# Order of the first weights and token tiles in the two front stages of a hybrid encoder

## The edit

In both fronts the first weight tile is loaded ahead of token tile 0, its high part is copied before anything else on ScalarE, and its low part is subtracted on VectorE instead of GpSimd. The second weight tile's load moves ahead of token tile 6 (it stood behind it), and its high part is copied one step of the loop later, ahead of the high part of tile 4 and no longer ahead of that of tile 3. In the even front ScalarE takes a square root of a constant at the start, so that the table of roots is loaded there.

```diff
@@ even front @@
+        warm = s.sb("warm", [P, 2])
...
+                w_load(0)
                 x_load(0)
                 sp.dma_start(ident[:, :], d["ident"][:, :]).then_inc(const_in, 16)
                 sp.dma_start(gcol[:, :], d["pre_col"][0]).then_inc(const_in, 16)
-                for i in range(1, 4):
-                    x_load(i)
-                w_load(0)
-                for i in range(4, 7):
+                for i in range(1, 6):
                     x_load(i)
                 w_load(1)
-                x_load(7)
+                for i in range(6, 8):
+                    x_load(i)
...
+                pool.memset(warm[:, :], 1.0).then_inc(warm_set, 1)
                 for i in range(NT):
-                    if i == 1:
-                        w_lo(0)
                     if i == 5:
                         w_lo(1)
...
+                act.wait_ge(warm_set, 1)
+                act.activation(warm[:, 1:2], warm[:, 0:1], ACT.Sqrt).then_inc(warm_done, 1)
+                w_hi(0)
                 act.wait_ge(const_in, 32)
                 square(0)
                 for i in range(NT + 2):
...
-                    if i in (1, 5):
-                        w_hi(i // 5)
+                    if i == 6:
+                        w_hi(1)
                     if i >= 2:
                         h_hi(i - 2)
...
+                dve.wait_ge(whi_done, 1)
+                tt(grouped(wlo[0][:, :, :]), by_group(wraw[:, :, :]), grouped(whi[0][:, :, :]).bitcast(F32), ALU.subtract).then_inc(wlo_done, 1)
                 dve.wait_ge(const_in, 32)
                 mean(0)
@@ odd front: the same moves, without the root of a constant @@
+                dve.wait_ge(whi_done, 1)
+                tt(wlo[0][:, :, :], wraw[:, :, :], whi[0][:, :, :].bitcast(F32), ALU.subtract).then_inc(wlo_done, 1)
```

More of the change, by code:

```diff
@@ L204, in even_front @@
         pb = [tq[:, 0:512], tq[:, 512:1024]]
-        const_in, s5_in = s.sem("const_in"), s.sem("s5_in")
+        const_in, s5_in, warm_set, warm_done = (s.sem(x) for x in ("const_in", "s5_in", "warm_set", "warm_done"))
         x_in = [s.sem(f"x_in{u}") for u in range(4)]
@@ L2215, in _ @@
                 sp.dma_start(gcol[:, :], d["pre_col"][1]).then_inc(const_in, 16)
[L2216 to L2219, removed]
+                for i in range(1, 6):
                     x_load(i)
                 w_load(1)
-                for i in range(7, NT):
+                for i in range(6, NT):
                     x_load(i)
```

## What the kernel has to compute

```python
def _rms(x, g):
    xf = x.astype(F32)
    y = xf * lax.rsqrt(jnp.mean(xf * xf, axis=-1, keepdims=True) + EPS)
    return (y * g.astype(F32)).astype(x.dtype)

# each layer: x <- x + RMSNorm_post(mixer(RMSNorm_pre(x)))
u_a, z_a, c_q, c_kv, k_rope, z_b = _split(h @ w_in, EVEN_SPLITS)                         # even layer
u_c, v_c, o_c, z_c, g_c, q_d, k_d, v_d, z_d, lr_d = _split(h @ w_in, ODD_SPLITS)         # odd layer
```

## Baseline

| | us |
|---|---|
| median of 3 runs (lowest to highest) | 3597.59 (3594.78 to 3600.36) |
| the profiled execution | 3594.78 |
| its span | 3593.2 |
| TensorE matmuls busy | 3433.5 (96%) |
| VectorE busy | 1628.4 (45%) |
| ScalarE busy | 1425.9 (40%) |
| GpSimd busy | 690.8 (19%) |

### Its profile

One profiled execution on the slowest core, in us unless ns is written; L12 is line 12 of the kernel. 1 busy time (PEld: TensorE's weight loads), 2 busy tenths in 40 slices (PEclk: granted clock), 3 DMA queues, 4 the chain that ended last, 5 costly groups with the idle time before them and its releaser, 6 DMA issues. The chain is left out here.

```text
span 3593.2 us, 44826 instructions
## 1 busy us (share of the span) xinstructions
PE 3433.5 (96%) x16726; PEld 2783.1 (77%) x16726; DVE 1628.4 (45%) x3011; ACT 1425.9 (40%) x2491; POOL 690.8 (19%) x495
## 2 busy tenths in 40 slices
PE   7999999979899999899799999999999989997998
PEld 5788888867688888788587878788888857775887
DVE  4899999436565656411403232222323314444311
ACT  4233332143276666400325545455562234443200
POOL 4122122120210110032321111111102122221231
PEclk9999999999899999999899999999999999998999
DMA  4333332276411211542323232323223443323532
GB/s 125 88 89 88 98 98 83 76 225 200 155 44 37 55 43 40 169 129 82 105 81 103 90 109 72 119 75 113 72 84 123 164 150 91 106 85 99 177 100 65
DMA packets 436742, 368.80 MB, mean 103 GB/s; under 512 B 73721, under 2 KB 373113, under 8 KB 436529
## 3 DMA queue, kind: packets, MB, share of 16 engines
q1 hardware_dynamic: 351088, 271.55, 26.2%
q10 hardware_dynamic: 85440, 94.39, 7.5%
HBM read 238.11 MB, written 127.75 MB: 102 GB/s over the span
## 5 line engine op out<-in xcount | busy, mean ns | idle before, releaser
L2690 PE MATMUL of_ring<-of_hhi,of_whi 128*128 128x512 f32 x1368 | 552.2, 404 | 2.3 <-POOL of_hlo L2272 1.3
L2692 PE MATMUL of_ring<-of_hhi,of_wlo 128*128 128x512 f32 x1368 | 536.3, 392 | 0.0
L2691 PE MATMUL of_ring<-of_hlo,of_whi 128*128 128x512 f32 x1368 | 534.6, 391 | 0.0
L2263 POOL TENSOR_TENSOR of_wlo<-of_wraw,of_whi 128x1024 fp32r<-128x1024 f32 x57 | 143.4, 2516 | 932.1 <-ACT of_whi L2296 932.1
L2690 PEld LDWEIGHTS of_ring<-of_hhi,of_whi 128*128 128x128 f32 x1368 | 257.9, 189 | 68.0 <-issue 15.4
L781 PE MATMUL ef_ring<-ef_hhi,ef_whi 128*128 128x512 f32 x744 | 298.4, 401 | 3.7 <-POOL ef_hlo L340 2.5
L2692 PEld LDWEIGHTS of_ring<-of_hhi,of_wlo 128*128 128x128 f32 x1368 | 257.8, 188 | 55.7
L2342 ACT ACTIVATE of_stage<-of_ring 128x512 f32<-128x512 f32 x219 | 127.2, 596 | 433.1 <-PE of_ring L2692 432.2
L2691 PEld LDWEIGHTS of_ring<-of_hlo,of_whi 128*128 128x128 f32 x1368 | 258.3, 189 | 49.5
L783 PE MATMUL ef_ring<-ef_hhi,ef_wlo 128*128 128x512 f32 x744 | 291.0, 391 | 0.0
L782 PE MATMUL ef_ring<-ef_hlo,ef_whi 128*128 128x512 f32 x744 | 290.3, 390 | 0.0
(11 more groups left out here) (401 smaller groups left out, 7455.7 us busy)
## 6 DMA issues: line engine op xcount, KB each, us to landing
of_wraw<-o_w_in SPq DMA_DIRECT2D x56, 512.0 KB, 3.9
ef_wraw<-e_w_in SPq DMA_DIRECT2D x29, 512.0 KB, 4.2
s_tmo<-of_stage ACTq DMA_DIRECT2D x48, 256.0 KB, 2.3
eo_raw<-s_yt SPq DMA_DIRECT2D x18, 512.0 KB, 5.5
oo_raw<-s_yt SPq DMA_DIRECT2D x18, 512.0 KB, 5.1
eo_raw<-e_w_out SPq DMA_DIRECT2D x16, 512.0 KB, 5.4
oo_raw<-o_w_out SPq DMA_DIRECT2D x16, 512.0 KB, 5.2
s_uc<-ef_stage ACTq DMA_DIRECT2D x24, 256.0 KB, 2.6
```

Source lines behind the costliest of these rows:

```text
L2263: pool.tensor_tensor(wlo[k % 2][:, :, :], wraw[:, :, :], whi[k % 2][:, :, :].bitcast(F32), ALU.subtract).then_inc(wlo_done, 1)
L2690: pe.matmul(out, ah, hhi[:, f, tc], start=(f == 0), stop=False)
L2691: pe.matmul(out, ah, hlo[:, f, tc], start=False, stop=False)
L2692: mm = pe.matmul(out, al, hhi[:, f, tc], start=False, stop=(f == KT - 1))
```

## Forecast, written ahead of the run

TensorE, busy for 96% of the span, was taken to set the time, with gains only from its gaps; 4.4 us (even front) plus 1.3 us (odd front) made 5.7 us, giving 3592 us, range 3587 to 3597 us.

## On the chip

About level: a run takes 0.23% less time than it did.

The changed kernel takes 3590.31 us (median of 15 runs, 3587.95 to 3595.75) against 3598.89 us for the kernel before (15 runs, 3594.78 to 3601.91): a ratio of 0.9977, 95% interval 0.9969 to 0.9985. It is 8.6 us or 0.23% faster; the interval, 5.4 to 11.2 us, excludes no change and includes 0.2%.

A forecast was written before the change was run, and what follows sets the result against it.

The forecast's parts named there:

- the two openings: Starts of the even and odd front stages, where TensorE waits for tile 3's low part from GpSimd; only place for gain.
- 4.4 + 1.3 = 5.7 us: Predicted net gain: 4.4 us at the even front's opening plus 1.3 us at the odd front's.
- its likeliest class: Whole kernel: time within 0.2% of before, chance 0.68; faster by over 0.2% had 0.28, slower 0.04.
- what goes: GpSimd before tile 3: first weight subtraction and idle time removed, at most 5.5 us even front, 3.8 us odd.
- what is taken back: Both openings: delay from the weight load ahead of token tile 0, 1 us even front, some 2.5 us odd.
- The step: Subtracting 1 us (even front) and some 2.5 us (odd) for the 512 KB weight load ahead of token tile 0.
- The odd front's spacing of tile 1: ScalarE's 2.21 us wait for tile 1, from which the odd front's delay of some 2.5 us was estimated.
- a hidden part of a delay: Even front: ScalarE's single early table load hides part of the weight load's delay, leaving 1 us taken back.
- the second conversion's idle time: GpSimd's idle time before tile 3's low part, claimed to go: 2.14 us even front, 1.02 us odd.
- the gain would reach the end: After the openings TensorE runs without a hole depending on the change, so all 5.7 us reach the kernel's end.
- The way to a slower kernel: Both fronts: later token tiles become the limit, 2.5 us lost in each, nothing recovered: 3602.5 us; slower had chance 0.04.

## Looking back

### Why the prediction was right, and where its sum was not

**The place.** The forecast was 3592 us, in a range of 3587 to 3597; 3590.31 us was measured. It said that the gain can come only from the two openings, where the first projection waits for GpSimd's low part of token tile 3. That holds, and it is the main cause of the result: the first projection starts 5.22 us earlier in the even front and 3.39 us earlier in the odd one, counted from that stage's first load, 8.61 us together, and the median fell by 8.58 us (interval 5.4 to 11.2). That the two agree so closely is in part chance: in the two profiled executions the lead of the changed kernel moved between 3.4 and 7.3 us after the even front. The forecast was 4.4 + 1.3 = 5.7 us, two thirds of the measured gain, and its likeliest class (within 0.2%) was missed narrowly: 0.23%. (5.5 less 1.0 is 4.5; the 4.4 is a slip of no weight.) That it came so near is luck too, as two errors worked against each other: what goes was put 2.8 us too high, and what is taken back was wrong by 5.6 us the other way in these traces.

**The gross gain was too high.** Removing the first weights' subtraction from GpSimd's chain (3.32 and 2.81 us) and its idle time before tile 3 (2.14 and 1.02 us) was to give up to 5.5 and 3.8 us. From tile 0's low part to the first projection the chain fell from 15.34 to 11.40 us (33.81 - 18.47; 28.59 - 17.19) and from 13.76 to 11.22 us: 3.94 and 2.54 us. GpSimd, now faster than its tokens, idles 0.97 + 0.34 us and 0.79 + 0.17 us between tiles 0 and 3, which accounts for most of the difference.

**The sum failed at what was taken back.** 1.0 us in the even front and 2.5 us in the odd one were subtracted because the first weights' load (512 KB) stands ahead of token tile 0. Measured is no delay at all: tile 0's low part starts 1.28 us earlier in the even front, and 0.85 us earlier, counted from the stage's first load, in the odd one. The step looked at the queue of loads and not at ScalarE's order. In the kernel before, ScalarE waited 2.20 and 1.51 us for the first weights and then converted them (1.96 and 1.06 us) ahead of tile 0's high part; the weights came last among the first loads, so that wait was part of the tokens' path. With the weights first, both fall into time in which ScalarE has nothing else to do. By itself this makes up for the load ahead of the tokens and no more. In the even front, without the early load of the table of roots, tile 0's low part starts at 18.40 us, as before (18.47); the 1.28 us come with that load. In the odd front it starts 13.77 to 14.32 us after the stage's first load in five kernels with the new order and 13.55 to 14.97 us in three with the old, so the 0.85 us are within the spread. The odd front's spacing of tile 1 was no measure of a load either: ScalarE waited 2.21 us for it before, and not at all after, with the weights ahead of it.

**The early table was worth more than a hidden part of a delay.** The prediction let the early table load of the even front hide part of the 1 us. With the root of a constant, which brings the table in early, left out of the changed kernel, the first projection of the even front starts at 30.48 us instead of 28.59, and tile 0's low part at 18.40 us instead of 17.19. Some 1.9 of the 5.2 us need it; the traces show 1.2 of them at tile 0, and the rest is within the spread of such marks (up to 0.8 us).

**What the two halves do.** With the first weights moved alone (and the early table) the kernel took 3595.49 us against 3600.00 and its two first projections started 2.89 and 1.44 us earlier than before; with the second weights loaded ahead of token tile 6 and converted later, and nothing else changed, they started 0.60 and 0.51 us later, and GpSimd's idle time before tile 3 grew (2.78 and 2.62 us); with all of it they started 5.22 and 3.39 us earlier. The prediction added the second conversion's idle time as a term of its own. It is one only while the load of the second weights waits for nothing: with a single raw buffer that load has to wait for the first subtraction, and the token tile queued behind it waits as well (6.02 us on ScalarE). In the changed kernel VectorE's subtraction ends at 9.46 us, where GpSimd's ended at 24.1, and so frees the buffer long before the load is issued at 17.01 us. The later conversion without the moved load gained 1.71 us in the even front and 0.26 us in the odd one.

**GpSimd or the buffer.** With the first weights' subtraction back on GpSimd the first projections of the changed kernel came 3.7 and 3.9 us later; with the token loads also put back ahead of the second weights, 1.8 and 2.5 us later. Half to two thirds of what the subtraction's place is worth is GpSimd's chain (with the slower scaling on VectorE that goes with it), the rest the raw buffer that it holds. Whether it has to be VectorE, or whether GpSimd could do it while it is still idle before tile 0, was not tried.

**The rest of the kernel.** That the gain would reach the end holds by the medians. In the two traces the last matmuls of the even front end 5.1 us earlier and those of the odd front 7.3 us earlier, but the spans differ by 3.4 us only: single executions do not show the whole of it at the end. The way to a slower kernel, token tiles that arrive later and become the limit with nothing recovered, did not occur: ScalarE's waits for them in the even front are 0.2 to 1.1 us each, and tile 0's low part is later in neither front. In part the tokens do set the pace now, in the 1.3 and 1.0 us for which GpSimd idles.

### What to carry to other kernels

When a load is put ahead of others, follow the engine that consumes both in its program order: a conversion that waits in front of the tokens costs them its wait and its length, and moved into the idle start it can pay for the load that now stands ahead of them. Moving a load up helps only if the buffer it writes is free by then, or everything queued behind it stops too; here half of the change alone lost 0.6 us in the even front, and on top of the other half it gained about two microseconds in each front. A table that the first tiles need is best loaded while ScalarE waits for its first data.

### What the runs showed of the hardware that was not expected

**GpSimd's subtraction stretches VectorE's work.** VectorE scales a token tile in 0.75 us when alone, as in the changed kernel:

```profile
19.73 0.75 DVE L531 TENSOR_SCALAR ef_area<-ef_area,ef_ss 128x1024 f32<-128x1024 f32 x1
```

With the first weights' subtraction put back on GpSimd, the scaling beside it took 3.18 us (19.16 to 22.34), ending 0.55 us after GpSimd's 18.95 to 21.79; with the load order of before as well it took 3.30 us (19.21 to 22.51), 0.54 us after GpSimd ended at 21.97. So work moved to GpSimd can delay the tokens on VectorE too. The Trainium skill, SBUF — State Buffer, section SBUF: two separate sides, says that VectorE and GpSimd share a pair of ports as an exclusive lock: where VectorE's instruction is in a two-port mode or has two inputs in SBUF, whichever of the two engines starts first holds the pair for the whole instruction, and the other is blocked. These ends agree with it: the scaling began second and ended half a microsecond after GpSimd's instruction. The rows do not tell the mode.

**An earlier full clock was given back.** The busy time and granted clock of TensorE in three stretches of the even front, before and then after (stretch, length, busy (matmuls), PEclk, DMA share, GB/s):

```profile
28.00:34.00 6.00, 2.16 (x9) 0.50 0.64 181
34.00:40.00 6.00, 6.00 (x21) 0.75 0.12 49
...
160.00:175.00 15.00, 12.38 (x67) 1.00 0.48 133
```

```profile
28.00:34.00 6.00, 5.64 (x23) 0.84 0.35 111
34.00:40.00 6.00, 6.00 (x37) 1.00 0.52 168
...
160.00:175.00 15.00, 12.63 (x67) 0.89 0.47 130
```

Before, TensorE transposed with gaps of up to 3.1 us and the first projection ran at half clock (1.2 GHz) until about 37 us, seven matmuls. After, the longest gap between transposes was 2.4 us, full clock (2.4 GHz) came after three matmuls of the projection, and the lead grew from 5.2 to 6.0 us. Between 160 and 175 us the changed kernel then ran four projection matmuls at the low clock, in a stretch that was at 1.00 before, and the lead fell to about 4.7 us. So by then the two had undone each other, and half a microsecond of the lead was gone; that the shorter gaps brought the earlier full clock is not shown, and what brought the later dip was not tested.
